# Delta heads of a hybrid encoder on eight cores: the finish of a head two slots later in each beat

## The edit

All slots of the finish are raised by two on TensorE, ScalarE and VectorE, with one exception: ScalarE's last copy, which would come to slot 25, is put in slot 24, the last of the beat, beside the one before it. VectorE's `off_diagonal` keeps slot 2. Preparation keeps its slots.

```diff
@@ TensorE, finish
-return [(4, turned, 0), (5, turned, 1), (6, turned, 2), (8, m5t, 0), (9, m5t, 1), (10, m5t, 2),
-        (11, u5, 0), (12, u5, 1), (13, u5, 2), (15, t5, 0), (16, t5, 1),
-        (18, y6_, 0), (19, y6_, 1), (21, u6, 0), (22, u6, 1)]
+return [(6, turned, 0), (7, turned, 1), (8, turned, 2), (10, m5t, 0), (11, m5t, 1), (12, m5t, 2),
+        (13, u5, 0), (14, u5, 1), (15, u5, 2), (17, t5, 0), (18, t5, 1),
+        (20, y6_, 0), (21, y6_, 1), (23, u6, 0), (24, u6, 1)]
@@ ScalarE, finish
-return [(3, place, 0), (3, place, 1), (3, place, 2), (3, place, 3),
-        (5, turned_out, 0), (6, turned_out, 1), (7, turned_out, 2),
-        (9, y5_out, 0), (10, y5_out, 1), (11, y5_out, 2),
-        (19, y6_out, 0), (20, y6_out, 1), (22, u6_out, 0), (23, u6_out, 1)]
+return [(5, place, 0), (5, place, 1), (5, place, 2), (5, place, 3),
+        (7, turned_out, 0), (8, turned_out, 1), (9, turned_out, 2),
+        (11, y5_out, 0), (12, y5_out, 1), (13, y5_out, 2),
+        (21, y6_out, 0), (22, y6_out, 1), (24, u6_out, 0), (24, u6_out, 1)]
@@ VectorE, finish
-return [(2, off_diagonal), (12, u5, 0), (13, u5, 1), (14, u5, 2), (16, t5, 0), (17, t5, 1)]
+return [(2, off_diagonal), (14, u5, 0), (15, u5, 1), (16, u5, 2), (18, t5, 0), (19, t5, 1)]
```

## What the kernel has to compute

```python
def gated_delta_scan(q, k, v, g, beta):
    # chunks of the sequence; g_cs = cumsum(g) in a chunk
    k_beta = kc * bc[..., None]
    v_beta = vc * bc[..., None]
    lower = jnp.where(strict, jnp.einsum('nbhid,nbhjd->nbhij', k_beta, kc) * decay, 0.0)
    t_inv = lax.linalg.triangular_solve(lower + eye, eye, left_side=True, lower=True, unit_diagonal=True)
    u = t_inv @ v_beta
    w = t_inv @ (k_beta * jnp.exp(g_cs)[..., None])
    qk = jnp.einsum('nbhid,nbhjd->nbhij', qc, kc) * decay

    def step(state, inp):
        u_i, w_i, qk_i, q_i, k_i, l_i = inp
        v_new = u_i - w_i @ state
        o_i = q_i @ state + qk_i @ v_new
        state = state * l_i[..., None, None] + jnp.swapaxes(k_i, -1, -2) @ v_new
        return state, o_i
```

## The kernel as it stood

| | before |
|---|---|
| median of 3 runs | 1619.85 us (1619.16 to 1718.28) |
| the profiled execution's own time | 1610.32 us |
| its span (slowest core, core 3) | 1608.6 us |
| spans of the eight cores | 1582.4 to 1608.6 us |
| granted TensorE clock, cores | 0.910 to 0.927 |
| TensorE busy | 1367.1 us (85%) |
| VectorE, ScalarE, GpSimd busy | 782.3, 636.6, 599.9 us |
| delta phase, core 3 | about 622 to 950 us |

### Its profile

The page is one execution under the profiler, slowest core; times in us unless marked ns, Lnnn a source line. Parts: engine busy times, 40 slices in busy tenths (PEclk is TensorE's granted clock), DMA queues, the critical chain, the costliest instruction groups (busy, mean ns, idle before and its releaser), DMA issues. The chain is left out here.

```text
span 1608.6 us, 21048 instructions; the slowest of 8 cores (1582.4 to 1608.6 us)
## 1 busy us (share of the span) xinstructions
PE 1367.1 (85%) x7851; PEld 1185.5 (74%) x7851; DVE 782.3 (49%) x1610; ACT 636.6 (40%) x1232; POOL 599.9 (37%) x703
## 2 busy tenths in 40 slices
PE   6699699989889997587887675969999997987997
PEld 6699698989889886476776654858989986764443
DVE  3866789789787644365655344042221215141001
ACT  4544445556343666355543224223333332141100
POOL 0000526454422056867676007554555553000000
PEclk9799899999989998789988767979999998987999
DMA  7234253232412533232211105523333320862760
GB/s 233 76 105 131 71 133 109 73 122 82 135 53 66 172 100 82 54 54 55 55 37 37 23 3 198 186 86 106 131 131 124 139 105 0 286 211 104 267 255 13
DMA packets 124970, 177.11 MB, mean 110 GB/s; under 512 B 49974, under 2 KB 107990, under 8 KB 113734
## 3 DMA queue, kind: packets, MB, share of 16 engines
q1 hardware_dynamic: 78918, 153.44, 30.6%
q10 hardware_dynamic: 45952, 22.34, 4.8%
HBM read 154.35 MB, written 21.41 MB: 109 GB/s over the span
## 5 line engine op out<-in xcount | busy, mean ns | idle before, releaser
L1472 DVE SCALAR_TENSOR_TENSOR begun<-begun 128x128 f32<-128x128 f32 (+1 forms) x664 | 276.9, 488 | 11.6 <-ACT begun L1188 9.2
L111 PE MATMUL ps<-in_xh,in_wh 128*128 128x330 f32 (+3 forms) x752 | 253.1, 339 | 13.3 <-DVE in_wl L1311 13.3
L112 PE MATMUL ps<-in_xl,in_wh 128*128 128x330 f32 (+3 forms) x752 | 244.0, 327 | 0.0
L113 PE MATMUL ps<-in_xh,in_wl 128*128 128x330 f32 (+3 forms) x752 | 243.6, 326 | 0.0
L2265 POOL TENSOR_TENSOR l_wl<-l_raw,l_wh 128x2048 fp32r<-128x2048 f32 x40 | 184.8, 4622 | 153.7 <-ACT l_wh L2404 153.7
L111 PEld LDWEIGHTS ps<-in_xh,in_wh 128*128 128x128 f32 (+2 forms) x752 | 143.2, 190 | 14.1 <-DVE in_wl L1311 13.3
L112 PEld LDWEIGHTS ps<-in_xl,in_wh 128*128 128x128 f32 (+2 forms) x752 | 143.4, 191 | 0.8
L113 PEld LDWEIGHTS ps<-in_xh,in_wl 128*128 128x128 f32 (+2 forms) x752 | 142.5, 189 | 0.3
L2510 DVE TENSOR_TENSOR xown<-xown_t 128x384 f32<-128x384 f32 x32 | 46.6, 1456 | 194.4 <-ACT xown_t L2434 194.0
L2404 ACT ACTIVATE l_wh<-l_raw 128x2048 fp32r<-128x2048 f32 x40 | 76.4, 1910 | 103.7 <-PE ps L113 95.8
L1320 DVE TENSOR_TENSOR in_wl<-in_raw,in_wh 128x2048 fp32r<-128x2048 f32 (+1 forms) x26 | 62.2, 2393 | 77.0 <-ACT in_wh L1119 77.0
(11 more groups left out here) (375 smaller groups left out, 3027.3 us busy)
## 6 DMA issues: line engine op xcount, KB each, us to landing
l_raw<-arg_w SPq DMA_DIRECT2D x32, 1024.0 KB, 5.0
l_w<-arg_w SPq DMA_DIRECT2D x16, 2048.0 KB, 9.6
in_raw<-arg_w_in SPq DMA_DIRECT2D x25, 1024.0 KB, 7.2
scr<-begun ACTq DMA_DIRECT2D x52, 256.0 KB, 2.4
l_raw<-arg_w_out SPq DMA_DIRECT2D x8, 1024.0 KB, 7.2
xt<-rows SPq DMA_DIRECT2D x8, 768.0 KB, 10.3
xt<-scr SPq DMA_DIRECT2D x11, 512.0 KB, 5.3
mix<-arg_xt SPq DMA_DIRECT2D x8, 524.0 KB, 10.8
```

Of the source, the lines that this page charges most:

```text
L111: pe.matmul(out, wh, xh, start=first, stop=False)
L112: pe.matmul(out, wh, xl, start=False, stop=False)
L113: return pe.matmul(out, wl, xh, start=False, stop=last)
L1472: ins = dve.scalar_tensor_tensor(out=out, in0=src, scalar=weight(v, j), in1=out, op0=ALU.mult, op1=ALU.add)
```

## On the chip

New time over old: 0.9919, so faster.

| | before | after |
|---|---|---|
| median of 20 runs each | 1618.05 us | 1603.36 us |
| range | 1610.15 to 1718.28 us | 1598.76 to 1709.61 us |
| ratio to before | | 0.9919 (0.9900 to 0.9938) |
| profiled execution's own time | 1610.32 us | 1622.03 us |
| spans of the eight cores, mean | 1595.3 us | 1601.7 us |

The account below looks back on a forecast made before the run. The prediction took a loop over two beats, through GpSimd's late inverse, to bound the delta phase. A gain of 3 x 4 = 12 us less 2 us of cost gave 10 us net: 1610 us, range 1601 to 1621.

Parts of the forecast that it names:

- The loop that the forecast named: Delta phase: placing, loading head h+2's blocks, GpSimd's solve, store, load, next placing; TensorE waited 40.3 us, GpSimd 37.7 us.
- That the loop sets the beat, and the gain is had once per two beats: Filled beats: heads 3 and 4 gain once, 5 and 6 twice, head 7 three times; 3 x 4 = 12 us.
- The gain per loop, about 4 us from what would run ahead of the placing: TensorE's state products and two Gram groups run during the wait for the inverse; blocks leave about 4 us earlier.
- The cost, 2 us forecast for the beats' end: Last finish products and copies fall next to the solve: 0.5 to 1 us in some beats without preparation, 2 us altogether.
- The other side, 1638 us: At the beat's end TensorE waits 2 to 3 us for ScalarE's copy in eight beats; loop gives nothing; no separate chance.

## Looking back

### Why the prediction came true, and which term of it was off

The kernel was forecast at 1610 us, 10 us faster than 1620, from a gain of 12 and a cost of 2 us. It came out at 1603.36 us, 13.1 us faster by the ratio (0.9919, 0.9900 to 0.9938). The loop that the forecast named is the cause. That the number came so near is in part luck: the part of the change from which the gain was counted brings nothing without another part, which was not counted.

**The main cause.** The delta phase's beats are as long as a loop over two of them. The placing of a head's inverse lets the beat go on; late in the beat the next-but-one head's blocks are loaded; GpSimd solves them in 31 us; they are stored and loaded; and they can be placed. The change shortened the first part of that loop, from the placing to the load of the blocks, from 29.2 to 24.6 us on average, and the loop from 75.4 to 70.1 us. Every beat shrank by half of it, 37.3 to 34.7 us, and the placings of heads 0 and 7 came from 264.6 to 248.2 us apart. That this is the cause, and not an order that is better in itself, was shown by taking the inverse's lateness away: with half of GpSimd's solve left out the same change gained nothing, and that stretch went from 225.0 to 230.8 us.

**That the loop sets the beat, and the gain is had once per two beats: right.** Heads 3 and 4 were to gain once, heads 5 and 6 twice, head 7 three times. Counted from head 0's, the placings of heads 3 and 5 came 5.1 and 11.1 us earlier; for head 7 it is 3 x 5.3 = 15.9 us against 16.4 measured. With half of the solve left out, TensorE's wait for the placing on core 3 fell from 40.3 to 7.5 us and the beat to 32.5 us.

**The gain per loop, about 4 us from what would run ahead of the placing: the step that failed in its size and in part in its reason.** It measured 5.3 us a loop. The prediction counted the state products and two Gram groups that would run while the inverse was on its way, from 743.2 to 747.63 us of one beat. They do run there, but that stretch of 4.4 us held the first transposes of x as well and ran in part at the lower clock: in the changed kernel's beat the same products took 2.7 us. The first copy of the diagonal blocks then comes 13.6 us behind the placing instead of 19.1. But finish steps that were moved down now stand in front of the second copy, which comes 6.5 us behind the first instead of 4.9. With the beginning of the finish late and its end (the third u5, t5, y6 and u6) put back, the net was nothing: 269.6 us between the placings of heads 0 and 7, against 264.6. Six of its cores ran at a clock of 0.79 to 0.83, but the two above 0.9 took 259.9 and 260.7 us, as long as the fastest cores of the kernel before (260.6 and 261.0), and 29.2 us from the placing to the load, as before.

**What the prediction left out: u5 against preparation's last steps.** The end of the finish late, with its beginning at the old slots, gave 10.4 of the 16.4 us. Nearly all of that needs u5. With u5 put back to its old slots and only t5, y6 and u6 late, 1.3 us were left, less than the 2.6 us by which two profiles of the changed kernel differ. Before, the first of u5's three groups of products stood ahead of preparation's first block transposes on TensorE and waited there for a copy, the other two stood ahead of the second ones, and all three of its subtractions stood ahead of the last decay on VectorE. Which of the two engines counts for more was not measured apart. Core 3, TensorE before (L1735 is u5, L340 preparation's transposes):

```profile
757.00 1.16 PE L1735 MATMUL ps<-gd_xt,gd_m 128*128 128x128 f32 x8 [1.37 <-ACT gd_m L1875]
...
759.32 0.60 PE L340 MATMUL ps<-ident,gd_nt 128*128 128x128 f32 x4
759.75 1.06 PE L1735 MATMUL ps<-gd_xt,gd_m 128*128 128x128 f32 x8
760.65 0.83 PE L1735 MATMUL ps<-gd_x,gd_m 128*128 128x128 f32 x6
...
764.29 0.60 PE L340 MATMUL ps<-ident,gd_nt 128*128 128x128 f32 x4
```

TensorE after, where the last u5 follows the last transposes:

```profile
754.90 0.60 PE L340 MATMUL ps<-ident,gd_nt 128*128 128x128 f32 x4
755.33 0.83 PE L1735 MATMUL ps<-gd_x,gd_m 128*128 128x128 f32 x6
```

and VectorE after (L1955 is u5, L441 the decay):

```profile
756.10 0.54 DVE L441 TENSOR_TENSOR gd_nt<-gd_nt,gd_ed 128x384 f32<-128x384 f32 x1
...
757.03 0.67 DVE L1955 TENSOR_TENSOR gd_ut<-gd_xt,ps 128x512 f32<-128x512 f32 x1
757.63 0.54 DVE L1955 TENSOR_TENSOR gd_ut<-gd_x,ps 128x384 f32<-128x384 f32 x1
```

After, two subtractions of u5 follow the decay that the diagonal waits for. The Trainium skill states in "PSUM — Partial Sum Buffer", section "Engine vs sequencer instructions", that the queues of ScalarE, VectorE and GpSimd are strict FIFO; the traces agree for ScalarE and VectorE: each runs its steps in the order of the slots, and a step that waits holds the ones behind it (ScalarE's 3.99 us before the copy of y6).

**Which wait goes with the time.** TensorE's wait for the placing does not; GpSimd's wait for the blocks does. Both are means of the eight cores, 620 to 985 us, beside the time between the placings of heads 0 and 7 (us):

| kernel | TensorE for the placing | GpSimd for the blocks | heads 0 to 7 |
|---|---|---|---|
| before | 39.0 | 36.9 | 264.6 |
| changed | 15.7 | 18.7 | 248.2 |
| changed, end of the finish put back | 15.6 | 44.3 | 269.6 |
| changed, beginning put back | 30.3 | 22.3 | 254.2 |
| before, only t5, y6 and u6 late | 24.1 | 34.9 | 263.3 |

The third kernel has as little wait at TensorE as the changed one and gains nothing. GpSimd's solve takes 31 to 32 us in all five, so what it waits is what the rest of the loop costs.

**The beginning on top of the end.** With the end late already, moving the beginning too gave the other 6.0 us, 254.2 to 248.2 (3.4 us by the second profile of the changed kernel, 250.8). TensorE's mean granted clock between the placings of heads 0 and 7 was 0.853 without it and 0.890 with it, so some of the gain may be the clock's. Two windows of core 3 show what a wait does to the clock: in the kernel before, right behind a wait for the placing (the columns after the busy times are the granted clock, the DMA share and GB/s), and in the changed kernel in the corresponding place:

```profile
743.00:746.00 3.00, 2.80 (x14) 2.83 (x15) 0.70 (x2) 1.89 (x6) 2.53 (x7) 0.51 0.58 142
746.00:750.00 4.00, 4.00 (x36) 3.95 (x36) 3.72 (x16) 1.74 (x6) 3.38 (x8) 1.00 0.02 4
```

```profile
738.00:741.00 3.00, 1.91 (x18) 1.67 (x18) 3.00 (x15) 2.11 (x7) 2.53 (x7) 1.00 0.01 3
```

After 4.8 us of idle time the granted clock was 0.51, the lower of its two levels, 1.2 GHz, and eight state products took 1.74 us against 1.06 in the changed kernel's beat. Behind this stands the Trainium skill's page "TensorE: Matmul & The Clock Gate", section "Part 1: The HAM clock gate", by which the clock is held at half by default and activity releases it; the rows agree. How the gain divides between the clock and the order was not measured apart.

**The cost, 2 us forecast for the beats' end: near in size.** No row had been given for it. From the placing of head 7 to the end of the phase it took 66.6 us instead of 65.2, and the first placing came 0.7 us later, together 2.1 us. With 16.4 us gained, the phase fell by 14.3 us, from 335.0 to 320.7. ScalarE's copy of y6 waits 29.2 us in the phase, but behind the load, where it holds up no load. The other side, 1638 us by TensorE waiting 2 to 3 us a beat at the beat's end, did not come: TensorE's wait for the last copies of the finish before the next solve was 1.2 us in all on core 3. New small waits did come inside the beat, 5.4 us for the copies of the turned x and 6.6 us (0.5 before) for u5's subtractions on core 3; the measured times hold them.

### What to carry to other kernels

Where a slow engine's result comes back a beat later, write down the loop: from the point that waits for the result to the point that releases the slow engine again. Work is well placed ahead of the wait or behind the release, and costs where it stands between the two. Between them, look at which steps lead to the release and what stands in front of them on each engine: here the steps that counted, u5, run ahead of the load in either order, but with the change fewer of them stand in front of the transposes and the decay that the load needs. The wait of the engine that needs the result is a poor measure, as it can vanish with nothing gained; the slow engine's own wait for its next input went with the time. Test such a change by making the slow engine fast: if the gain stays, it was not the loop.

### What the runs showed of the hardware

A TensorE wait of 4.8 us cost more than itself. The granted clock in the 3 us behind it was 0.51, and the four transposes that came first took 1.08 us instead of 0.60. In the changed kernel, with fewer such waits, the clock of the whole stretch between the placings of heads 0 and 7 was 0.890 instead of 0.855, mean of eight cores. These waits are not all that sets it: with the beginning of the finish late and its end put back, TensorE's wait for the placing was as short (15.6 us, 15.7 in the changed kernel), and six cores had 0.79 to 0.83.

The two round trips through HBM, of 176 KB each, were a quarter of the loop before the change, with what their steps waited in the engines' queues: 4.5 + 4.8 us from the last diagonal copy to the start of the substitution, and 5.9 + 4.0 us from the inverse's store to its placing, 19.2 of 75.4 us. The issues themselves show only 0.4 to 2.5 us as the profile records them.
